# Retention on 64-row operands without a zero-padded query tile, and value compression with both block halves in one stationary tile

## The chip, the cores and the metric

The kernel runs on all 8 cores of one Trainium2 chip. Each core computes one 128-row tile of the sequence of 1024 tokens, and no core talks to another. The metric is the device time of one launch in microseconds, that of the slowest core.

## The reference

A hybrid decoder layer in float32. Two parts of it are touched here. The first is retention over 8 heads (keys of 64, values of 128), the second the value side of the block compression of the sparse attention (2 groups, value width 64, blocks of 32 tokens at a stride of 16).

```python
RET_HEADS, RET_DV, RET_DK = 8, 128, 64
...
inner = jnp.einsum('bhcd,bhsd->bhcs', qi, ki) * dmat[None]
o = (jnp.einsum('bhcs,bhse->bhce', inner, vi)
     + jnp.einsum('bhcd,bhde->bhce', qi, R) * xi[None, :, :, None])
...
idx = jnp.arange(n_cmp)[:, None] * CMP_STRIDE + jnp.arange(CMP_LEN)[None, :]
blocks = src[:, idx] + pe[:, None, :]
blocks = blocks.transpose(0, 3, 1, 2, 4).reshape(B_, G, n_cmp, CMP_LEN * d)
return jax.nn.gelu(blocks @ w1) @ w2
```

Around it stand the norms, the projections, three attention branches (compressed, selected, window), the output product, a SwiGLU FFN and the layer embeddings.

## The kernel before

A core holds its own query tile and all the keys before it. The five engines each run one fixed program, and semaphores order them; no scheduler moves anything. Weights arrive in units of 128x1024 floats by DMAs that SyncE issues (L289) into a ring of 5 places. ScalarE rounds a unit to a high part (L296), VectorE makes the low part (L304), and TensorE multiplies three times (`mm3`, L315 to L317) for float32 accuracy. Unit u+4 may be split when unit u has been used. In the order of time the phases are: the norm and the sums of past keys (0 to about 92 us), `OwnRetention`, `KeysAndValues` (from about 144 us), `Attention` (from about 236 us) and `Tail` (output product, FFN, embedding).

`OwnRetention.tensor` projects own values and the state (`rv0`, `rv1`), own queries (`rq`) and the attention's queries (`nq0`, `nq1`, `nq2`), four units each. Between these stand the steps of retention, all of them plain float32 matmuls, of which each shows as two records of PE (and two of PEld, the weight load):

- After `nq0` the queries are turned. ScalarE copies keys and queries out (L672): two heads share a tile of 128 rows, 64 rows each. VectorE copies the same queries into `q_spread` (L702, 2 copies), in which each head has 128 columns of its own and zeros in the other head's rows. GpSimd has zeroed it and `state` before (L653, L654).
- After `nq1`, the scores (L770): 4 matmuls of 256 columns, over all 128 rows. VectorE multiplies them by the decay matrix (L716, 2 products), ahead of its split of the fourth unit of `nq2`.
- After `nq2`, for each half of the heads, 2 matmuls of queries against the block-diagonal `state` (L779, 256 columns) and 4 of decayed scores against values (L783, 128 columns), into one bank. ScalarE copies the result out (L688).

In `KeysAndValues.tensor`, after the keys, stand the key compression (L1096: 32 matmuls of 96x96 weights and 132 columns), the window keys of group 0, the value compression (L1102: 16 matmuls with weights of 128 rows and 64 columns, 132 columns moving), and the window keys of group 1. The 132 columns are 2 groups of 66: 64 block starts, and the position embedding's own columns, whose result is the bias. VectorE copies that bias (L1003), ScalarE applies the GELU (L944), loads the table of Exp (L947), and copies window keys (L950).

Of the kernel before, what the change touches and what calls it, by code (L numbers as in the profile page):

```python
# [612 lines left out]
class OwnRetention:  # L613
# [5 lines left out]
    def __init__(self, K, A):  # L619
        self.K, self.A, self.nc = K, A, K.nc  # L620
        sem = K.nc.alloc_semaphore
        z = AT["z"]
        K.own_hi, K.own_lo = K.pair("own", [P, NK, P], z)
        K.nq = K.place("nq", [P, NH * DK], F32, z + 8)
        K.o = K.place("ret_o", [P, RH, RDV], F32, z + 14)
        self.v_own = K.place("rv_own", [P, DM], F32, z + 18)
        self.q_own = K.place("rq_own", [P, HALF], F32, z + 22)
        self.k_t = K.place("rk_t", [P, RP, P], F32, z + 24)
        self.q_t = K.place("rq_t", [P, RP, P], F32, z + 26)
        self.q_spread = K.place("rq_spread", [P, RP, 2, P], F32, z + 28)  # L630
        self.state = K.place("state", [P, RP, 2 * RDV], F32, z + 32)
# [4 lines left out]
        self.copied, self.zeroed, self.landed = sem("own_copied"), sem("own_zeroed"), K.t_landed[0]  # L636
        self.v_out, self.state_out, self.q_out = sem("rv_out"), sem("state_out"), sem("rq_out")
        self.turned, self.kq_out, self.spread = sem("rkq_turned"), sem("rkq_out"), sem("rq_spread_out")
# [11 lines left out]
    def gpsimd(self, pool):  # L650
        nc, K = self.nc, self.K
        pool.wait_ge(K.x_used, 2 * PAST)
        nc.gpsimd.memset(self.state[:], 0.0).then_inc(self.zeroed, 1)  # L653
        nc.gpsimd.memset(self.q_spread[:], 0.0).then_inc(self.zeroed, 1)  # L654
        for own, h in ((K.own_hi, K.h_hi), (K.own_lo, K.h_lo)):
# [28 lines left out]
    def scalar_late(self, act):  # L684
        nc, K = self.nc, self.K
        act.wait_ge(K.ret_summed, 1)
        for h in range(RH):
            nc.scalar.activation(K.o[:, h, :], K.ps[:, self.O_BANK[h // HB], (h % HB) * RDV:(h % HB + 1) * RDV], ACT.Copy,  # L688
                                 scale=K.const("xi")[:, h:h + 1]).then_inc(self.o_out, 1)

    def vector(self, dve):
        nc, K, S = self.nc, self.K, self.K.S
        for name in self.ORDER:
            a, b = units_of(S, name)
            for u in range(a, b):
                S.split_low(dve, u + S.PAIRS)
                if name == "nq1" and u == a:
                    dve.wait_ge(self.kq_out, 2)
                    q_turned = K.ps[:, self.QT_BANK, :].rearrange("p (a n) -> p a n", a=RP)
                    for e in range(2):  # L700
                        rows = slice(e * RDK, (e + 1) * RDK)
                        nc.vector.tensor_copy(self.q_spread[rows, :, e, :], q_turned[rows]).then_inc(self.spread, 1)  # L702
            if name in ("rv0", "rv1"):
                ch = int(name[-1])
                dve.wait_ge(self.zeroed, 2)
                dve.wait_ge(S.used, b)
                for pp in range(2):
                    for e in range(2):
                        rows, cols = slice(e * RDK, (e + 1) * RDK), slice(e * RDV, (e + 1) * RDV)
                        nc.vector.tensor_copy(self.state[rows, 2 * ch + pp, cols], K.ps[rows, self.STATE_BANK[ch][pp], cols])\  # L710
# [25 lines left out]
    def tensor(self, pe):  # L736
# [29 lines left out]
        pe.wait_ge(self.kq_out, 2)  # L766
        pe.wait_ge(self.spread, 2)
        pe.wait_ge(self.state_out, 8)
        for i in range(RP):
            m = nc.tensor.matmul(K.ps[:, self.SCORE_BANK[i // 2], (i % 2) * 2 * P:(i % 2 + 1) * 2 * P], self.k_t[:, i, :],  # L770
                                 flat(self.q_spread[:, i]), start=True, stop=True)
            if i % 2:
                m.then_inc(self.scored, 1)
        project_own(K, pe, "nq2", K.ps[:, self.NQ_BANK[2], :], own_hi, own_lo)
        pe.wait_ge(self.decayed, 2)
        for half in range(2):
            bank = K.ps[:, self.O_BANK[half], :]
            for i in range(2):
                nc.tensor.matmul(bank[:, i * 2 * RDV:(i + 1) * 2 * RDV], self.q_t[:, 2 * half + i, :], self.state[:, 2 * half + i, :],  # L779
                                 start=(i == 0), stop=False)  # L780
            for i in range(HB):
                h = HB * half + i
                m = nc.tensor.matmul(bank[:, i * RDV:(i + 1) * RDV], self.inner[:, h, :], self.v_own[:, h * RDV:(h + 1) * RDV],  # L783
                                     start=False, stop=(i == HB - 1))
        m.then_inc(K.ret_summed, 1)
# [8 lines left out]
class KeysAndValues:  # L794
# [6 lines left out]
    def __init__(self, K, A, ret):  # L801
# [13 lines left out]
        self.w1k = K.place("w1k", [DK, CMP_LEN, DK], F32, x + 12.75)  # L815
        self.w1v = K.place("w1v", [P, CMP_LEN // 2, DV], F32, x + 24.75)
        self.w2k, self.w2v = K.place("w2k", [DK, DK], F32, x + 28.75), K.place("w2v", [DV, DV], F32, x + 29.125)
        self.gk, self.gv = K.place("gelu_k", [DK, NG, NCMP], F32, x + 29.375), K.place("gelu_v", [DV, NG, NCMP], F32, x + 29.875)
        self.bias = K.place("pe_bias", [P, 2], F32, x + 30.375)
        self.pe_k, self.pe_v = K.place("pe_k", [DK, CMP_LEN], F32, x + 30.5), K.place("pe_v", [P, CMP_LEN // 2], F32, x + 30.75)  # L820
# [11 lines left out]
        self.loaded, self.zeroed = K.t_landed[1], sem("cmp_zeroed")  # L832
        self.biased, self.active = sem("cmp_biased"), sem("cmp_active")
        self.mapped, self.high, self.low = sem("cmp_mapped"), sem("cmp_high"), sem("cmp_low")
        self.ks_high, self.ks_low = sem("ks_high"), sem("ks_low")
# [16 lines left out]
        self.hid_k = K.ps[0:DK, self.HID_K, 0:NG * CMPN].rearrange("p (g n) -> p g n", g=NG)  # L852
        self.hid_v = K.ps[0:DV, self.HID_V, 0:NG * CMPN].rearrange("p (g n) -> p g n", g=NG)
        self.out_k = K.ps[0:DK, self.MAP_K, 0:NG * NCMP]
# [53 lines left out]
    def scalar(self, act):  # L908
# [31 lines left out]
        for g, u in enumerate(range(self.w0, self.w1)):  # L940
            S.split_high(act, u + S.PAIRS)
            act.wait_ge(self.biased, 1 + g)
            hidden, active, rows = ((self.hid_k, self.gk, DK), (self.hid_v, self.gv, DV))[g]
            nc.scalar.activation(active[:], hidden[:, :, 0:NCMP], ACT.Gelu_apprx_tanh, bias=self.bias[0:rows, g:g + 1])\  # L944
                .then_inc(self.active, 1)
            if g == NG - 1:
# [19 lines left out]
    def vector(self, dve):  # L966
# [32 lines left out]
        for g, u in enumerate(range(self.w0, self.w1)):  # L999

            hidden, rows = ((self.hid_k, DK), (self.hid_v, DV))[g]
            dve.wait_ge(self.hidden, g + 1)
            nc.vector.tensor_copy(self.bias[0:rows, g:g + 1], hidden[:, 0, NB:NB + 1]).then_inc(self.biased, 1)  # L1003
            S.split_low(dve, u + S.PAIRS)
# [23 lines left out]
    def tensor(self, pe):  # L1028
# [927 lines left out]
```

## Time and profile before

| what | value |
|---|---|
| median of 2 runs | 495.9 us (495.58 to 496.23) |
| the profiled execution | 496.62 us, with a span of 494.7 us on its slowest core |
| spans of the 8 cores | 492.6 to 494.7 us |
| granted clock of TensorE | 0.998 to 1.000 on every core |
| PE busy | 98% of the span |

The span goes from the first to the last instruction of the slowest core; 1.9 us of the profiled execution lie around it. The chain of waits follows the work that ended last back from release to release; its pieces are timed from end to end, so that a piece is what a group adds to the path. In the timeline a row is timed from its start, and a matmul's own duration overlaps the next one's.

### The profile page before, as it was taken

To read this page: it belongs to the slowest core of one execution; us is meant where nothing else is said; L and a number is where in the kernel's file an instruction comes from. 1 tells how busy PE (TensorE), PEld (TensorE's weight loads), DVE (VectorE), ACT (ScalarE), POOL (GpSimd) and SP (SyncE) were. 2 spreads that over 40 slices of the span, in tenths; PEclk is the share of its full clock that TensorE was granted. 3 is DMA by queue.
4 is the path that set the end of the run, shared out by engine and by line. 5 is a ranking of instruction groups with operands and counts; after the bars stand their busy time and mean duration, and the time that the engine had idled before them with its cause. 6 is when DMAs were issued, how large, how long until landed. Compare 5 with 4: busy or idle time off the path is not lost.

```text
span 494.7 us, 7086 instructions; the slowest of 8 cores (492.6 to 494.7 us)
## 1 busy us (share of the span) xinstructions
PE 482.7 (98%) x2592; PEld 411.0 (83%) x2592; DVE 338.0 (68%) x496; ACT 314.9 (64%) x490; POOL 70.4 (14%) x101
## 2 busy tenths in 40 slices
PE   8999999999999999999999999999999999999997
PEld 7788788898799888899788889888887778888866
DVE  2722744357762745323788897878899989999996
ACT  3773543346653401104898988989877888788884
POOL 0003300300003000000751541233201000000011
PEclk9999999999999999999999999999999999999999
DMA  7996000497994511020743234936319999999991
GB/s 205 337 324 204 2 1 1 103 293 202 286 236 177 160 42 44 1 73 0 216 127 107 107 109 139 304 141 214 106 44 291 342 337 337 328 325 344 326 320 47
DMA packets 27810, 90.34 MB, mean 183 GB/s; under 512 B 3872, under 2 KB 4512, under 8 KB 27680
## 3 DMA queue, kind: packets, MB, share of 16 engines
q1 hardware_dynamic: 27632, 89.88, 56.7%
q8 instruction: 21, 0.34, 0.3%
q14 instruction: 13, 0.11, 0.1%
q10 hardware_dynamic: 144, 0.00, 0.0%
HBM read 89.35 MB, written 0.52 MB: 182 GB/s over the span
## 4 chain that ended last, share of the span: by engine, by line
PE 80%; DMA 7%; DVE 5%; ACT 4%; issue 2%; POOL 1%; SPq 0%; DVEq 0%; ACTq 0%
PE ps L315 23%; PE ps L317 22%; PE ps L316 22%; DMA stage<-in_weights 6%; PE ps L1460 4%; PE ps L1472 2%; PE ps L1473 2%; DMA x_turned<-in_x_t 2%; ACT w_hi L296 2%; PE ps L1096 1%; DVE w_lo L304 1%; PE ps L1102 1%; DVE probs_t_lo L1395 1%; DVE kz L547 1%; POOL kz_lo L443 1%
## 5 line engine op out<-in xcount | busy, mean ns | idle before, releaser
L296 ACT ACTIVATE w_hi<-stage 128x1024 fp32r<-128x1024 f32 (+2 forms) x147 | 151.0, 1039 | 69.7 <-PE ps L317 55.7
L304 DVE TENSOR_TENSOR w_lo<-stage,w_hi 128x1024 fp32r<-128x1024 f32 (+2 forms) x147 | 175.0, 1214 | 24.3 <-ACT w_hi L296 22.1
L315 PE MATMUL ps<-w_hi,h_hi 128*128 128x512 f32 (+2 forms) x152 | 56.1, 369 | 1.1 <-DVE w_lo L304 0.8
L316 PE MATMUL ps<-w_lo,h_hi 128*128 128x512 f32 (+2 forms) x152 | 55.2, 363 | 0.0
L317 PE MATMUL ps<-w_hi,h_lo 128*128 128x512 f32 (+2 forms) x152 | 55.1, 363 | 0.0
L315 PE MATMUL ps<-w_hi,own_t_hi 128*128 128x512 f32 (+1 forms) x128 | 48.9, 382 | 0.8 <-DVE own_t_lo L1608 0.3
L317 PE MATMUL ps<-w_hi,own_t_lo 128*128 128x512 f32 (+1 forms) x128 | 48.2, 377 | 0.0
L316 PE MATMUL ps<-w_lo,own_t_hi 128*128 128x512 f32 (+1 forms) x128 | 48.2, 377 | 0.0
L1395 DVE TENSOR_TENSOR probs_t_lo<-ps,probs_t_hi 128x512 fp32r<-128x512 f32 x56 | 37.0, 686 | 7.1 <-ACT probs_t_hi L1347 6.4
L1347 ACT ACTIVATE probs_t_hi<-ps 128x512 fp32r<-128x512 f32 x56 | 32.4, 595 | 12.3 <-PE ps L1460 6.2
L1335 ACT ACTIVATE probs<-probs,least 128x640 f32<-128x640 f32 (+2 forms) x48 | 36.8, 771 | 1.9 <-DVE least L1387 1.9
L315 PE MATMUL ps<-h_hi,w_hi 128*128 128x512 f32 (+2 forms) x104 | 37.6, 362 | 0.0
L316 PE MATMUL ps<-h_lo,w_hi 128*128 128x512 f32 (+2 forms) x104 | 37.5, 360 | 0.0
L317 PE MATMUL ps<-h_hi,w_lo 128*128 128x512 f32 (+2 forms) x104 | 37.4, 360 | 0.0
L1460 PE MATMUL ps<-ident,probs 128*128 128x128 f32 x224 | 32.4, 273 | 2.1 <-DVE probs_t_lo L1395 2.1
L315 PEld LDWEIGHTS ps<-w_hi,h_hi 128*128 128x128 f32 x152 | 28.6, 188 | 6.2 <-DVE w_lo L304 1.9
L317 PEld LDWEIGHTS ps<-w_hi,h_lo 128*128 128x128 f32 x152 | 28.6, 188 | 4.5
L316 PEld LDWEIGHTS ps<-w_lo,h_hi 128*128 128x128 f32 x152 | 28.7, 189 | 3.6
L1460 PEld LDWEIGHTS ps<-ident,probs 128*128 128x128 f32 x224 | 26.2, 140 | 5.6 <-DVE probs_t_lo L1395 3.0
L315 PEld LDWEIGHTS ps<-w_hi,own_t_hi 128*128 128x128 f32 x128 | 24.1, 188 | 7.0 <-issue 1.3
L518 DVE TENSOR_TENSOR x_split_lo<-x_rows,x_split_hi 128x512 fp32r<-128x512 f32 x14 | 9.6, 691 | 27.5 <-ACT x_split_hi L464 27.5
L317 PEld LDWEIGHTS ps<-w_hi,own_t_lo 128*128 128x128 f32 x128 | 24.1, 188 | 4.5
(238 smaller groups left out, 997.6 us busy)
## 6 DMA issues: line engine op xcount, KB each, us to landing
stage<-in_weights SPq DMA_DIRECT2D x139, 512.0 KB, 13.8
x_rows<-in_x SPq DMA_DIRECT2D x8, 512.0 KB, 14.0
x_turned<-in_x_t SPq DMA_DIRECT2D x7, 512.0 KB, 11.9
stage<-in_weights SPq DMA_DIRECT2D x4, 304.0 KB, 4.3
w1k<-in_w_k SPq DMA_DIRECT2D x1, 1152.0 KB, 10.0
stage<-in_weights SPq DMA_DIRECT2D x2, 384.0 KB, 7.7
x_turned<-in_x_t SPq DMA_DIRECT2D x2, 256.0 KB, 4.9
stage<-in_weights SPq DMA_DIRECT2D x2, 256.0 KB, 5.4
```

Source lines behind the costliest of these rows:

```text
L296: self.nc.scalar.activation(self.hi[u % self.PAIRS][:, 0:self.U.width(u)], self.stage(u), ACT.Copy)\
L304: self.nc.vector.tensor_tensor(self.lo[u % self.PAIRS][:, 0:w], self.stage(u), self.hi[u % self.PAIRS][:, 0:w].bitcast(F32), ALU.subtract)\
L315: nc.tensor.matmul(out, a[0], b[0], start=start, stop=False)
L316: nc.tensor.matmul(out, a[0], b[1], start=False, stop=False)
L317: return nc.tensor.matmul(out, a[1], b[0], start=False, stop=stop)
L518: nc.vector.tensor_tensor(self.x_lo[:, n % self.SLOTS, :], self.x[:, half, t, :], self.x_hi[:, n % self.SLOTS, :].bitcast(F32), ALU.subtra ...
L1335: m = nc.scalar.activation(e[:, hh, a:a + size], e[:, hh, a:a + size], ACT.Exp, bias=self.least[:, slot, b, hh:hh + 1], scale=-1.0, accum_ ...
L1347: nc.scalar.activation(self.t_hi[:, i % 2, :], K.ps[:, 4 + i % 2, :], ACT.Copy).then_inc(self.high, 1)
L1395: nc.vector.tensor_tensor(self.t_lo[:, i % 2, :], K.ps[:, 4 + i % 2, :], self.t_hi[:, i % 2, :].bitcast(F32), ALU.subtract)\
L1460: m = nc.tensor.transpose(K.ps[:, 4 + i % 2, col:col + P], self.E[pair % 2][:, hh, a:a + P], K.ident[:])
L1472: nc.tensor.matmul(self.O, v, self.t_hi[:, i % 2, cols], start=(n == 0 and c == 0), stop=False)
L1473: m = nc.tensor.matmul(self.O, v, self.t_lo[:, i % 2, cols], start=False, stop=(n == NBATCH - 1 and c == 1))
```

## The change

Retention: `q_spread` and its zeros go, with VectorE's two copies into it. `state` loses its zero blocks and takes half the room. A head's scores and its product with the state are matmuls over 64 rows now: even heads on rows 0 to 63, odd heads on 64 to 127, in turn, and each half writes a bank of its own. The products with the state no longer stand behind the wait for the decayed scores, and the scores are released once, after all 8, not after each half.

Compression: the weights of position r of the first half block and of the second are laid side by side (128 columns), so 8 matmuls over the same 132 columns give both halves, one on rows 0 to 63 of the bank, one on 64 to 127. The halves belong to neighbouring starts: ScalarE copies the second half's rows one column further on, VectorE adds the first half, and the GELU reads that sum. The keys' compression is unchanged.

```diff
@@ OwnRetention.vector
-                    for e in range(2):
-                        rows = slice(e * RDK, (e + 1) * RDK)
-                        nc.vector.tensor_copy(self.q_spread[rows, :, e, :], q_turned[rows]).then_inc(self.spread, 1)
...
-                for half in range(2):
-                    dve.wait_ge(self.scored, half + 1)
-                    nc.vector.tensor_tensor(flat(self.inner[:, HB * half:HB * (half + 1), :]), K.ps[:, self.SCORE_BANK[half], :],
-                                            self.dmat[:, halves[half]], ALU.mult).then_inc(self.decayed, 1)
+                dve.wait_ge(self.scored, 1)
+                by_head = lambda t: t.rearrange("p (h n) -> p h n", n=P)
+                for e in range(2):
+                    nc.vector.tensor_tensor(self.inner[:, e::2, :], by_head(K.ps[:, self.SCORE_BANK[e], :]),
+                                            by_head(self.dmat[:])[:, e::2, :], ALU.mult).then_inc(self.decayed, 1)
@@ OwnRetention.tensor
-        pe.wait_ge(self.spread, 2)
         pe.wait_ge(self.state_out, 8)
+
+        key_rows = [slice(e * RDK, (e + 1) * RDK) for e in range(2)]
         for i in range(RP):
-            m = nc.tensor.matmul(K.ps[:, self.SCORE_BANK[i // 2], (i % 2) * 2 * P:(i % 2 + 1) * 2 * P], self.k_t[:, i, :],
-                                 flat(self.q_spread[:, i]), start=True, stop=True)
...
+            for e, rows in enumerate(key_rows):
+                m = nc.tensor.matmul(K.ps[:, self.SCORE_BANK[e], i * P:(i + 1) * P], self.k_t[rows, i, :], self.q_t[rows, i, :],
+                                     start=True, stop=True)
+        m.then_inc(self.scored, 1)
         project_own(K, pe, "nq2", K.ps[:, self.NQ_BANK[2], :], own_hi, own_lo)
+        for i in range(RP):
+            for e, rows in enumerate(key_rows):
+                nc.tensor.matmul(K.ps[:, self.O_BANK[e], i * RDV:(i + 1) * RDV], self.q_t[rows, i, :], self.state[rows, i, :],
+                                 start=(i == 0), stop=False)
         pe.wait_ge(self.decayed, 2)
...
@@ KeysAndValues.scalar
+            if g == 1:
+                act.wait_ge(self.hidden, 2)
+                nc.scalar.activation(self.sum_v[:], self.hid_v[DV:2 * DV, :, 1:NB + 2], ACT.Copy).then_inc(self.later_out, 1)
             act.wait_ge(self.biased, 1 + g)
...
@@ KeysAndValues.vector
+            if g == 0:
+                nc.vector.tensor_copy(self.bias[0:DK, :], self.hid_k[:, 0, NB:NB + 1]).then_inc(self.biased, 1)
+            else:
+                dve.wait_ge(self.later_out, 1)
+                nc.vector.tensor_tensor(self.sum_v[:], self.hid_v[0:DV, :, 0:NB + 1], self.sum_v[:], ALU.add).then_inc(self.biased, 1)
@@ KeysAndValues.tensor
-        for l in range(0, CMP_LEN, 2):
-            c, r = divmod(l // 2, CMP_STRIDE // 2)
-            m = nc.tensor.matmul(self.hid_v, self.w1v[:, l // 2, :], self.vc[:, :, r, c:c + CMPN], start=(l == 0), stop=(l == CMP_LEN - 2))
+        for r in range(CMP_STRIDE // 2):
+            m = nc.tensor.matmul(self.hid_v, self.w1v[:, r, :], self.vc[:, :, r, 0:CMPN], start=(r == 0), stop=(r == CMP_STRIDE // 2 - 1))
```

The rest of the diff drops the two memsets, their semaphores and the waits on them, renumbers O_BANK in ScalarE's copies, writes `state` without column blocks, and lays the weights out on the host.

On TensorE, behind the last unit of `nq2` (`w_hi`, `h_hi` and the like are operands of the three-fold products; the rows after are the `values` projection):

```order
 L317 MATMUL ps<-w_hi_75,h_lo 128x512
-L779 MATMUL ps<-state,rq_t 128x256 x2
-L783 MATMUL ps<-rv_own,inner 128x128 x4
-L779 MATMUL ps<-state,rq_t 128x256 x2
-L783 MATMUL ps<-rv_own,inner 128x128 x4
+L769 MATMUL ps<-state,rq_t 128x128 x8
+L775 MATMUL ps<-rv_own,inner 128x128 x8
 L315 MATMUL ps<-h_hi,w_hi_76 128x384
```

The four products with the state become eight of half the width, and they all stand ahead of the eight with the values.

On TensorE, between the window keys of group 0 and of group 1:

```order
 L316 MATMUL ps<-h_lo,w_hi_76 96x320
 L317 MATMUL ps<-h_hi,w_lo_80 96x320
-L1102 MATMUL ps<-vc,w1v 64x132 x16
+L1100 MATMUL ps<-vc,w1v 128x132 x8
 L315 MATMUL ps<-h_hi,w_hi_77 96x320
 L316 MATMUL ps<-h_lo,w_hi_77 96x320
```

Half of the matmuls go, and the result takes 128 rows.

On VectorE, from the last low part of `nq1` to the fourth unit of `nq2` (`w_lo` is a low part):

```order
 L304 TENSOR_TENSOR w_lo_79<-stage_59,w_hi_75 128x1024
-L702 COPY rq_spread<-ps 64x4x128 x2
 L304 TENSOR_TENSOR w_lo_80<-stage_55,w_hi_76 128x1024
 L304 TENSOR_TENSOR w_lo_81<-stage_56,w_hi_77 128x1024
 L304 TENSOR_TENSOR w_lo_82<-stage_57,w_hi_78 128x1024
-L716 TENSOR_TENSOR inner<-ps,dmat 128x512 x2
+L707 TENSOR_TENSOR inner<-ps,dmat 128x4x128 x2
 L304 TENSOR_TENSOR w_lo_79<-stage_58,w_hi_75 128x1024
```

The two copies ahead of three of `nq2`'s low parts go; the decay products stand where they stood.

## Rows read from the trace of the kernel before

**Rows 1.** The page: span, busy time and the chain's shares

```profile
span 494.7 us, 7086 instructions; the slowest of 8 cores (492.6 to 494.7 us)
...
PE 482.7 (98%) x2592; PEld 411.0 (83%) x2592; DVE 338.0 (68%) x496; ACT 314.9 (64%) x490; POOL 70.4 (14%) x101
...
PE 80%; DMA 7%; DVE 5%; ACT 4%; issue 2%; POOL 1%; SPq 0%; DVEq 0%; ACTq 0%
```

**Rows 2.** Chain of waits at retention (start us, us, what)

```profile
133.25 1.79 PE ps L770 x8
135.04 0.23 PE ps L315
...
139.16 0.35 PE ps L315
...
140.68 0.86 PE ps L779 x4
141.54 0.89 PE ps L783 x8
142.44 0.87 PE ps L779 x4
143.30 0.89 PE ps L783 x8
```

**Rows 3.** Chain of waits at the two compressions

```profile
206.99 7.26 PE ps L1096 x64
...
221.24 3.77 PE ps L1102 x32
225.01 0.32 PE ps L315
225.33 0.15 PE ps L316
```

**Rows 4.** Timeline, matmuls of 192 and 256 columns (start us, us, engine, [idle before <-releaser])

```profile
307.27 0.25 PE L315 MATMUL ps<-kw_hi,nq_split_hi 96*128 96x192 f32 x1
307.36 0.28 PE L316 MATMUL ps<-kw_lo,nq_split_hi 96*128 96x192 f32 x1
307.47 0.28 PE L317 MATMUL ps<-kw_hi,nq_split_lo 96*128 96x192 f32 x1
307.58 0.30 PE L1472 MATMUL ps<-probs_t_hi,v_win 128*128 128x256 f32 x1
```

**Rows 5.** Timeline, matmuls with small weights

```profile
233.20 0.44 PE L1122 MATMUL ps<-w2v,gelu_v 64*63 64x64 f32 x4
```

**Rows 6.** Timeline of DVE and ACT between nq1 and the values

```profile
131.56 1.41 DVE L702 COPY rq_spread<-ps 64x512 f32<-64x512 f32 x2
133.01 3.50 DVE L304 TENSOR_TENSOR w_lo<-stage,w_hi 128x1024 fp32r<-128x1024 f32 x3
134.08 1.06 ACT L296 ACTIVATE w_hi<-stage 128x1024 fp32r<-128x1024 f32 x1 [0.25 <-DMA stage<-in_weights]
135.67 1.66 ACT L296 ACTIVATE w_hi<-stage 128x1024 fp32r<-128x1024 f32 x2
136.53 1.29 DVE L716 TENSOR_TENSOR inner<-ps,dmat 128x512 f32<-128x512 f32 x2
139.01 0.19 PEld L315 LDWEIGHTS ps<-w_hi,h_hi 128*128 128x128 f32 x1 [0.27 <-DVE w_lo L304]
```

**Rows 7.** Timeline of DVE and ACT around the value compression's end

```profile
222.57 1.04 ACT L296 ACTIVATE w_hi<-stage 128x1024 fp32r<-128x1024 f32 x1
225.23 0.36 ACT L944 ACTIVATE gelu_v<-ps,pe_bias 64x126 f32<-64x126 f32 x1 [1.62 <-DVE pe_bias L1003]
232.21 0.89 DVE L1008 TENSOR_TENSOR kw<-ps,rstd_row 96x320 f32<-96x320 f32 x2 [5.88 <-PE ps L317]
```

**Rows 8.** Windows: stretch, busy us of PE, PEld, DVE, ACT, POOL, clock, DMA share, GB/s

```profile
360.00:365.00 5.00, 4.40 (x35) 3.99 (x34) 4.67 (x9) 3.72 (x8) 0.00 (x0) 1.00 0.00 0
...
405.00:440.00 35.00, 35.00 (x159) 28.77 (x158) 32.84 (x31) 27.95 (x29) 0.00 (x0) 1.00 1.00 331
```

More of the change, by code:

```diff
@@ L629, in __init__ @@
         self.q_t = K.place("rq_t", [P, RP, P], F32, z + 26)
-        self.q_spread = K.place("rq_spread", [P, RP, 2, P], F32, z + 28)
-        self.state = K.place("state", [P, RP, 2 * RDV], F32, z + 32)
+        self.state = K.place("state", [P, RP, RDV], F32, z + 32)
         self.dmat = K.place("dmat", [P, RH * P], F32, z + 36)
@@ L635, in __init__ @@
                                           (("gn_stats", [P, RH, 6], 0), ("gn_mv", [P, RH, 2], 192), ("gn_rstd", [P, RH], 256)))
-        self.copied, self.zeroed, self.landed = sem("own_copied"), sem("own_zeroed"), K.t_landed[0]
+        self.copied, self.landed = sem("own_copied"), K.t_landed[0]
         self.v_out, self.state_out, self.q_out = sem("rv_out"), sem("state_out"), sem("rq_out")
-        self.turned, self.kq_out, self.spread = sem("rkq_turned"), sem("rkq_out"), sem("rq_spread_out")
+        self.turned, self.kq_out = sem("rkq_turned"), sem("rkq_out")
         self.scored, self.decayed, self.o_out = sem("ret_scored"), sem("ret_decayed"), sem("ret_o_out")
@@ L652, in gpsimd @@
         pool.wait_ge(K.x_used, 2 * PAST)
-        nc.gpsimd.memset(self.state[:], 0.0).then_inc(self.zeroed, 1)
-        nc.gpsimd.memset(self.q_spread[:], 0.0).then_inc(self.zeroed, 1)
         for own, h in ((K.own_hi, K.h_hi), (K.own_lo, K.h_lo)):
@@ L687, in scalar_late @@
         for h in range(RH):
-            nc.scalar.activation(K.o[:, h, :], K.ps[:, self.O_BANK[h // HB], (h % HB) * RDV:(h % HB + 1) * RDV], ACT.Copy,
+            nc.scalar.activation(K.o[:, h, :], K.ps[:, self.O_BANK[h % 2], (h // 2) * RDV:(h // 2 + 1) * RDV], ACT.Copy,
                                  scale=K.const("xi")[:, h:h + 1]).then_inc(self.o_out, 1)
@@ L709, in vector @@
                         rows, cols = slice(e * RDK, (e + 1) * RDK), slice(e * RDV, (e + 1) * RDV)
-                        nc.vector.tensor_copy(self.state[rows, 2 * ch + pp, cols], K.ps[rows, self.STATE_BANK[ch][pp], cols])\
+                        nc.vector.tensor_copy(self.state[rows, 2 * ch + pp, :], K.ps[rows, self.STATE_BANK[ch][pp], cols])\
                             .then_inc(self.state_out, 1)
@@ L766, in tensor @@
         pe.wait_ge(self.kq_out, 2)
-        pe.wait_ge(self.spread, 2)
         pe.wait_ge(self.state_out, 8)
+        key_rows = [slice(e * RDK, (e + 1) * RDK) for e in range(2)]
         for i in range(RP):
-            m = nc.tensor.matmul(K.ps[:, self.SCORE_BANK[i // 2], (i % 2) * 2 * P:(i % 2 + 1) * 2 * P], self.k_t[:, i, :],
-                                 flat(self.q_spread[:, i]), start=True, stop=True)
-            if i % 2:
-                m.then_inc(self.scored, 1)
+            for e, rows in enumerate(key_rows):
+                m = nc.tensor.matmul(K.ps[:, self.SCORE_BANK[e], i * P:(i + 1) * P], self.k_t[rows, i, :], self.q_t[rows, i, :],
+                                     start=True, stop=True)
+        m.then_inc(self.scored, 1)
         project_own(K, pe, "nq2", K.ps[:, self.NQ_BANK[2], :], own_hi, own_lo)
+        for i in range(RP):
+            for e, rows in enumerate(key_rows):
+                nc.tensor.matmul(K.ps[:, self.O_BANK[e], i * RDV:(i + 1) * RDV], self.q_t[rows, i, :], self.state[rows, i, :],
+                                 start=(i == 0), stop=False)
         pe.wait_ge(self.decayed, 2)
[L776 to L784, printed above, removed]
+        for e in range(2):
+            for i in range(RP):
+                h = 2 * i + e
+                m = nc.tensor.matmul(K.ps[:, self.O_BANK[e], i * RDV:(i + 1) * RDV], self.inner[:, h, :], self.v_own[:, h * RDV:(h + 1) * RDV],
+                                     start=False, stop=(i == RP - 1))
         m.then_inc(K.ret_summed, 1)
@@ L815, in __init__ @@
         self.w1k = K.place("w1k", [DK, CMP_LEN, DK], F32, x + 12.75)
-        self.w1v = K.place("w1v", [P, CMP_LEN // 2, DV], F32, x + 24.75)
+        self.w1v = K.place("w1v", [P, CMP_STRIDE // 2, 2 * DV], F32, x + 24.75)
         self.w2k, self.w2v = K.place("w2k", [DK, DK], F32, x + 28.75), K.place("w2v", [DV, DV], F32, x + 29.125)
         self.gk, self.gv = K.place("gelu_k", [DK, NG, NCMP], F32, x + 29.375), K.place("gelu_v", [DV, NG, NCMP], F32, x + 29.875)
-        self.bias = K.place("pe_bias", [P, 2], F32, x + 30.375)
+        self.bias = K.place("pe_bias", [P, 1], F32, x + 30.375)
+        self.sum_v = K.place("hidden_v", [DV, NG, NB + 1], F32, x + 30.875)
         self.pe_k, self.pe_v = K.place("pe_k", [DK, CMP_LEN], F32, x + 30.5), K.place("pe_v", [P, CMP_LEN // 2], F32, x + 30.75)
@@ L833, in __init__ @@
         self.biased, self.active = sem("cmp_biased"), sem("cmp_active")
+        self.later_out = sem("cmp_later_half_out")
         self.mapped, self.high, self.low = sem("cmp_mapped"), sem("cmp_high"), sem("cmp_low")
@@ L852, in __init__ @@
         self.hid_k = K.ps[0:DK, self.HID_K, 0:NG * CMPN].rearrange("p (g n) -> p g n", g=NG)
-        self.hid_v = K.ps[0:DV, self.HID_V, 0:NG * CMPN].rearrange("p (g n) -> p g n", g=NG)
+        self.hid_v = K.ps[:, self.HID_V, 0:NG * CMPN].rearrange("p (g n) -> p g n", g=NG)
         self.out_k = K.ps[0:DK, self.MAP_K, 0:NG * NCMP]
@@ L941, in scalar @@
             S.split_high(act, u + S.PAIRS)
+            if g == 1:
+                act.wait_ge(self.hidden, 2)
+                nc.scalar.activation(self.sum_v[:], self.hid_v[DV:2 * DV, :, 1:NB + 2], ACT.Copy).then_inc(self.later_out, 1)
             act.wait_ge(self.biased, 1 + g)
-            hidden, active, rows = ((self.hid_k, self.gk, DK), (self.hid_v, self.gv, DV))[g]
-            nc.scalar.activation(active[:], hidden[:, :, 0:NCMP], ACT.Gelu_apprx_tanh, bias=self.bias[0:rows, g:g + 1])\
-                .then_inc(self.active, 1)
+            hidden, active, bias = ((self.hid_k, self.gk, self.bias[0:DK, :]), (self.sum_v, self.gv, self.sum_v[:, 0, NB:NB + 1]))[g]
+            nc.scalar.activation(active[:], hidden[:, :, 0:NCMP], ACT.Gelu_apprx_tanh, bias=bias).then_inc(self.active, 1)
             if g == NG - 1:
@@ L1934 @@
     shared["w1_k"] = np.ascontiguousarray(w1.transpose(1, 0, 2))
-    w1 = np.asarray(inputs["cmp_w1_v"])[0].reshape(CMP_LEN // 2, 2 * DV, DV)
-    shared["w1_v"] = np.ascontiguousarray(w1.transpose(1, 0, 2))
+    w1 = np.asarray(inputs["cmp_w1_v"])[0].reshape(2, CMP_STRIDE // 2, 2 * DV, DV)
+    shared["w1_v"] = np.ascontiguousarray(w1.transpose(2, 1, 0, 3).reshape(2 * DV, CMP_STRIDE // 2, 2 * DV))
     shared["pe_k"] = np.ascontiguousarray(np.asarray(inputs["cmp_pe_k"])[0].T)
```

6 lines of the change are left out of this document (removed).

## The prediction

> **What bounds the kernel now.** I read the page first. PE is busy for 98% of a span of 494.7 us, PE holds 80% of the chain that ended last, and VectorE and ScalarE are busy for two thirds of the span [rows 1]. So an edit pays where it shortens PE's own stream, and for that the chain of waits in order of time is the next view: its pieces run from end to end, so that the steps add up. At retention it shows 1.79 us for the scores (8 records), 0.86 and 0.87 us for the products with the state, and 0.89 us for each set of 8 records with the values [rows 2]. At the compressions it shows 7.26 us for 64 records of keys and 3.77 us for 32 of values [rows 3]. All of it is on PE's path and PE waits for nobody there, with one exception: ahead of the last unit of `nq2` it waits for VectorE's low part [rows 6], and the product there adds 0.35 us to the chain where its neighbours add 0.23 [rows 2]. What is cut elsewhere in these stretches reaches the end, if nothing else becomes late.
>
> **The compression, worked out.** Before: 3.77 us, and the first product behind adds 0.32 us where one of its shape adds 0.15 [rows 3]. One record with 132 columns costs 7.26/64 = 0.113 us where the weights are 96 wide [rows 3]; 32 of them would be 3.63, so the values lose 0.14 us going in and 0.17 coming out. Both losses stand only where the weights are 64 columns wide. So the old total is 3.77 + 0.17 = 3.94 us. After: 8 matmuls are 16 records over the same 132 columns, now with weights of the full 128 columns, at 0.113: 1.81 us, and no losses, since the weights before, in and behind the step are then all wider than 64. That is 2.13 us less. Bounds: if both losses stayed (0.31), 1.82 less; if the wider weights cost as much as the records of 192 columns show, 0.11 us each [rows 4], nothing changes, as 0.113 is above that. For the two losses the Trainium skill, TensorEngine Tiling (Array Packing), Key Properties, has the rule that changing the tiling mode drains the engine. By that rule, the trace agrees at this step, with 0.14 and 0.17 us; and the same rule speaks against the other half of this change, which enters and leaves a 64-row mode twice.
>
> **What hangs on the compression's result.** ScalarE gets a copy of 64 rows by 130 columns and VectorE an addition in place of a copy of one column. I price the ScalarE copy like the GELU on 64x126, 0.36 us [rows 7], and the addition below that. The result is ready 1.96 us after 221.24 less the losses, at about 223.1. ScalarE is busy with a split until 223.61 [rows 7], so copy, addition and GELU end near 224.7, before the GELU ended until now (225.59). Its reader comes after the 16 products of the window keys' two halves, whose end VectorE awaits at 232.21 [rows 7], or near 230.1 in the new order. Cover is over 5 us, so these edits cost nothing; without it they would cost about 0.7 us. VectorE's one split that stands behind the addition has the same cover.
>
> **Retention, the price of one record.** The trace of before has no matmul that runs on half of the rows while another has the other half. It bounds it. From above: 128 columns cost 0.89/8 = 0.111 us a record [rows 2], and nothing overlaps; 16 records are 1.78 us. From below: the two halves overlap wholly, so that 8 matmuls take 9 steps of 0.111 = 1.0 us. Between them: PE has shown that it can start a pair of weight load and matmul faster than 0.111, where both are small: four records of 64 columns last 0.44 us together, the last of them 0.22 us by its kind's duration, so they start 0.22/3 = 0.073 us apart [rows 5]. I take that as the pace of two alternating halves: 16 x 0.073 = 1.17 us. The change of mode I price like the one in the compression, 0.31 us for in and out (bound from below 0). So a step of 16 records takes 1.48 us in the forecast, 2.09 if nothing overlaps, 1.0 at best.
>
> **Products with the state.** Before 0.86 + 0.87 = 1.73 us [rows 2]. After: 1.48, which is 0.25 less (0.36 more if nothing overlaps, 0.73 less at best). The 16 records with the values keep their 1.78 us and only stand together. Moved ahead of the wait for the decayed scores, the products gain nothing more: those are done at 137.82 [rows 6], and PE gets there at 140.68 [rows 2].
>
> **Scores.** Before 1.79 us. After 1.48, 0.31 less; but here the gain runs into the wait for VectorE. The order on VectorE is three low parts, the two decay products, then the low part that PE awaits. The two copies into `q_spread` (1.41 us) go, yet the three low parts can't all move up by that, since ScalarE's high parts set them: the third's ends at 134.08 + 1.06 = 135.14, held by its DMA [rows 6], so its low part (3.50/3 = 1.17 us, 1.2 with what they overlap) ends at 136.4 in place of 136.51. The decay products follow for 1.29 us, and the awaited low part comes about 0.12 us earlier than now. PE, at the last unit of `nq2` 0.31 us sooner, waits there longer. So of the scores' gain 0.12 us is left. If nothing overlaps, the scores take 2.09 us, 0.30 more, of which the 0.12 of the old wait is paid back: 0.18 more. The single release of the scores costs nothing: they end near 134.7 and VectorE comes to them at 136.4.
>
> **The rest.** The memsets (GpSimd, idle before them) and the waits on them are off the path. The splits of the `values` units have slack of several microseconds, as PE takes them one unit at a time from 143 us on. Behind the compression PE sets the pace again, and the window keys, the queries and the attention move as one.
>
> **Sum.** -2.13 (compression) - 0.12 (scores) - 0.25 (state) = -2.50 us. Against the profiled execution of 496.62 us (span 494.7 and 1.9 around it) that is 494.1; that execution lies 0.7 above the median of the runs, 495.9, and from the median it is 493.4 us. About 2%, 9.9 us, is what a measurement of this kernel can tell from no change, so this stays well inside.
>
> **Rival 1: the halves take turns, no overlap.** The records of 192 columns speak for it. Where a product of 320 columns adds 0.15 us to the chain [rows 3], 192 columns should add 0.15 x 192/320 = 0.09. The first of them does, the next two take 0.11 (307.36 to 307.47 to 307.58) [rows 4]. Something other than the columns asks for 0.11 us there, and I read it as the load of 128-wide weights. Weights on 64 rows are still 128 wide here. Then the sum is -2.13 + 0.18 + 0.36 = -1.59: 494.3 us. For the forecast and against this speaks that loads for different halves touch different rows. The Trainium skill, TensorE: Matmul & The Clock Gate, LDWEIGHTS, says that a load takes P/1.2 ns, where P is its columns and not its rows; 128 columns would be 107 ns, 16 loads 1.71 us if they line up, which is an estimate from that page and close to this rival's 1.78. Against that estimate stands the Trainium skill, TensorEngine Tiling (Array Packing), Key Properties: different tiles load and multiply in parallel. No row here decides between them.
>
> **Rival 2: the tail gives nothing back.** From 405 to 440 us the DMA share is 1.00 at 331 GB/s [rows 8]. Were the weight stream set by its bytes from a start that doesn't move, the end would stay: 495.9 us. Against it: from 360 to 365 the queues carry nothing [rows 8], so the stream starts when the attention's end frees its places, and moves with it.
>
> **Rival 3, slower: each turn from one half to the other costs a change of mode.** In 8 matmuls in turn there are 7 turns; at the 0.16 us that one way costs in the compression, each step of 16 records is 2.09 + 1.1 = 3.2 us. Scores then add 1.3 us, the state 1.5, and with -2.13 the sum is +0.6: 496.5 us. It decides from about 0.11 us a turn on. Against it speaks that both halves are one mode.
>
> **Rival 4: whole overlap and free changes of mode.** State -0.73, scores still -0.12 by VectorE's wait, compression -2.13: -2.98, 492.9 us.
>
> **How the numbers follow.** The forecast has 0.44, rival 1 0.30, rival 2 0.08, rival 3 0.07, rival 4 0.11. The cases lie between 492.9 and 496.5; with 0.5 to 0.9 us for a run's scatter (0.65 between the two runs shown) and for slack that I don't see, 492.0 to 495.6 holds all but the slower rival and most of rival 2. None of them comes near 9.9 us: 0.98 for within 2%, 0.01 for each side.
>
> **What would show it.** In the changed kernel's chain: L1100 x16 at 1.8 us and the L315 behind it at 0.15; L763 x16 and L769 x16 at about 1.5 us each with their entries and exits (1.8 and more is rival 1, 3 is rival 3); in the timeline, records of L769 that start 0.07 us apart, not 0.11; a longer wait of L315 for VectorE at the last unit of `nq2`, near 138.9 us; L775 x16 still 1.78; the tail's stages 2.5 us earlier, each as long as before. The forecast is wrong if the shift at 146 us is not some 0.4 us, at 236 us not some 2.5, or if it shrinks on the way to the end.

## The result, and the profile after

The changed kernel takes 493.77 us (median of 11 runs, 493.02 to 495.21) against 496.16 us of the kernel before beside it (10 runs). The ratio is 0.9952, with a 95% interval from 0.9939 to 0.9965: 2.4 us less, where 2.5 was forecast. It is a sure gain and far inside 2%. In a few executions of every kernel one die runs at a lower granted clock (0.87 and 0.92 in one of the changed kernel's, 534.2 us); neither the ratios nor the last column of the table below count those.

The page of the changed kernel:

```profile
span 491.4 us, 7082 instructions; the slowest of 8 cores (489.4 to 491.4 us)
...
PE 479.3 (98%) x2592; PEld 407.9 (83%) x2592; DVE 337.1 (69%) x494; ACT 315.2 (64%) x491; POOL 68.0 (14%) x99
```

PE is as full as before, and its count of records is the same 2592. The spans of the slowest cores differ by 3.3 us, but those are two different cores of two executions; the medians of the eight spans, 493.2 and 491.0, differ by 2.2, near the timed 2.4.

The chain of waits of the changed kernel at retention, and further down at the compressions (start us, us, what), which answers to [rows 2, 3]:

```profile
126.97 6.81 DMA stage<-in_weights
133.78 0.02 issue
133.80 1.07 ACT w_hi L296
134.87 0.02 issue
134.90 0.03 DVE w_lo L304
134.93 1.22 issue
136.16 1.29 DVE inner L707 x2
137.44 1.14 DVE w_lo L304
138.59 0.04 issue
138.63 0.50 PE ps L315
...
140.30 1.09 PE ps L769 x16
141.40 1.98 PE ps L775 x16
...
206.16 7.26 PE ps L1095 x64
...
220.41 1.81 PE ps L1100 x16
222.23 0.15 PE ps L315
```

Read the compression first. 3.77 us with 0.32 behind has become 1.81 with 0.15 behind. Then the state. PE is said here to be in the 64-row mode while it multiplies over half of the rows; the time that the first records of such a step lose is the way in, the time that the first ones behind it lose is the way out. The 16 records with the state take 1.09 us, and the 16 with the values take 1.98 where they took 1.78, since the way out falls to them. Together 3.07 in place of 3.51. The scores are not in the chain. It goes round them: a unit's DMA, ScalarE's high part, VectorE's decay products (the 1.22 us that the view calls issue hold VectorE's low part of that unit), the low part behind, and only then PE.

The same place in the timeline of the changed kernel (start us, us, engine), which answers to [rows 6]:

```profile
131.99 0.39 PE L317 MATMUL ps<-w_hi,h_lo 128*128 128x512 f32 x1
132.31 0.97 PEld L763 LDWEIGHTS ps<-rq_t,rk_t 64*128 64x128 f32 x16 [0.36 <-issue]
132.31 1.16 PE L763 MATMUL ps<-rq_t,rk_t 64*128 64x128 f32 x16
...
133.40 0.50 PE L315 MATMUL ps<-w_hi,h_hi 128*128 128x512 f32 x1
...
133.74 0.40 PE L316 MATMUL ps<-w_lo,h_hi 128*128 128x512 f32 x1
...
133.80 1.06 ACT L296 ACTIVATE w_hi<-stage 128x1024 fp32r<-128x1024 f32 x1 [1.22 <-DMA stage<-in_weights]
...
134.90 1.23 DVE L304 TENSOR_TENSOR w_lo<-stage,w_hi 128x1024 fp32r<-128x1024 f32 x1 [1.06 <-ACT w_hi L296]
...
136.16 1.29 DVE L707 TENSOR_TENSOR inner<-ps,dmat 128x512 f32<-128x512 f32 x2
...
137.36 3.33 DVE L304 TENSOR_TENSOR w_lo<-stage,w_hi 128x1024 fp32r<-128x1024 f32 x4
...
138.63 0.50 PE L315 MATMUL ps<-w_hi,h_hi 128*128 128x512 f32 x1 [0.79 <-DVE w_lo L304]
```

Three starts of PE price the score step. From L317 to L316 it is 133.74 - 131.99 = 1.75 us, where two neighbours alone take 0.46: 1.29 us, 0.50 less than the 1.79 of before. What was saved there PE spends waiting: 0.79 us at the last unit of `nq2`.

To compare kernels without the luck of one core, the table takes the first start of four groups of PE on each of the 8 cores of a trace, and the median over the cores of the distance to the next (us). The wait is PE's for VectorE between the scores and the values. The last column is of another kind: each execution has a span for each of its 8 cores, the median of them is taken, and the median of that over the executions is compared with that of the kernel before on the same chip. It is steadier than the slowest core, of which the metric is made, but it is not the metric.

```text
kernel                     scores to   keys' to values'  values' to    from there   wait, median  median core,
                           keys' comp. compression       cmp. mapping  to the end   of 8 cores    us less
before                     73.95       14.3              12.0          261.05       0.15
changed                    73.5        14.2              10.0          261.2        0.6
  the same, second time    73.6        14.25             10.0          261.05       0.65          2.25
compression only           74.0        14.3              10.0          261.3        0.2           1.5
retention only             73.75       14.3              12.1          260.95       0.75          0.25
decay products later       72.9        14.25             10.0          261.0        0.0           3.3
  the same, second time    72.55       14.2              10.0          261.05       0.0           3.3
before, decay pr. later    73.55       14.4              12.0          260.9        0.0           0.5
state early                72.2        14.25             10.0          261.05       0.0           3.7
both                       72.1        14.25             10.0          261.2        0.0           4.0
scores twice               73.4        14.2              10.0          261.75       0.0           2.0
```

A gain of 2.0 us stands in the third column, 0.35 to 0.45 in the first, and some 0.1 in the second, where the way into the mode of 64-wide weights falls (14.34 and 14.25 us when the starts are read to the ns). The stretch to the end gives nothing back that stands out of its own scatter: between the kernels it runs from 260.9 to 261.3 us, with 261.75 once.

### The profile page after: what moved, and what is told of

It reads as the page before. It is cut to its first block, busy times and chain, and to the rows that moved or that the text cites. A ratio compares the mean times of both kernels' runs of the same rounds, so it can differ in the third digit from the quotient of the medians.

```text
span 491.4 us, 7082 instructions; the slowest of 8 cores (489.4 to 491.4 us)
## 1 busy us (share of the span) xinstructions
PE 479.3 (98%) x2592; PEld 407.9 (83%) x2592; DVE 337.1 (69%) x494; ACT 315.2 (64%) x491; POOL 68.0 (14%) x99
## 4 chain that ended last, share of the span: by engine, by line
PE 81%; DVE 6%; DMA 4%; ACT 4%; issue 2%; POOL 1%; SPq 0%; DVEq 0%; ACTq 0%
PE ps L315 23%; PE ps L317 23%; PE ps L316 23%; PE ps L1458 4%; DMA stage<-in_weights 3%; PE ps L1470 2%; PE ps L1471 2%; DVE w_lo L304 2%; DMA x_turned<-in_x_t 2%; PE ps L1095 1%; ACT w_hi L296 1%; DVE probs_t_lo L1393 1%; DVE kz L547 1%; POOL kz_lo L443 1%; ACT probs_t_hi L1345 0%
## 5 line engine op out<-in xcount | busy, mean ns | idle before, releaser
L316 PE MATMUL ps<-w_lo,h_hi 128*128 128x512 f32 (+2 forms) x152 | 55.3, 364 | 0.0
L317 PE MATMUL ps<-w_hi,h_lo 128*128 128x512 f32 (+2 forms) x152 | 55.1, 362 | 0.0
L317 PE MATMUL ps<-w_hi,own_t_lo 128*128 128x512 f32 (+1 forms) x128 | 48.2, 376 | 0.0
L316 PE MATMUL ps<-w_lo,own_t_hi 128*128 128x512 f32 (+1 forms) x128 | 48.2, 376 | 0.0
L316 PE MATMUL ps<-h_lo,w_hi 128*128 128x512 f32 (+2 forms) x104 | 37.5, 360 | 0.0
L317 PE MATMUL ps<-h_hi,w_lo 128*128 128x512 f32 (+2 forms) x104 | 37.4, 360 | 0.0
L317 PEld LDWEIGHTS ps<-w_hi,h_lo 128*128 128x128 f32 x152 | 28.6, 188 | 4.6
L316 PEld LDWEIGHTS ps<-w_lo,h_hi 128*128 128x128 f32 x152 | 28.7, 188 | 3.5
L317 PEld LDWEIGHTS ps<-w_hi,own_t_lo 128*128 128x128 f32 x128 | 24.1, 188 | 4.5
```

What stands on the lines that cost most here:

```text
L316: nc.tensor.matmul(out, a[0], b[1], start=False, stop=False)
L317: return nc.tensor.matmul(out, a[1], b[0], start=False, stop=stop)
```

## The experiments

### The change again, and each half of it alone

The kernel of the change, then it with the retention parts of the diff taken back, then with the compression parts taken back. Of the last, the core is:

```diff
 # retention only: the compression of before
-        for r in range(CMP_STRIDE // 2):
-            m = nc.tensor.matmul(self.hid_v, self.w1v[:, r, :], self.vc[:, :, r, 0:CMPN], start=(r == 0), stop=(r == CMP_STRIDE // 2 - 1))
+        for l in range(0, CMP_LEN, 2):
...
```

> The changed kernel again, beside its parts on one chip. The account of its trace (theory): the compression gives 2.1 us, the products with the state 0.4, the scores nothing, since PE then waits at the last unit of nq2. So the ratio to before should be 0.995 (2.5 us of 496). Rival (the scores' 0.5 us reach the end too): 0.994, 3.0 us.

> The compression in the new form, retention as before. Theory: it is worth 2.13 us by itself, 1.81 for 16 records in place of 3.77, and 0.17 at the first product behind, all of it reaching the end: ratio 0.9957. Rival (the two parts lean on each other, so that one alone gives less than its share): under 1.5 us. In the trace: 16 records in 1.81 us, the next product 0.15.

> Retention in the new form, the compression as before. Theory: the two steps of 16 records take 1.29 us each with their changes of mode; the products with the state give 0.44 us, the scores' 0.5 us are lost in the wait for the low part of nq2's last unit, so 0.4 us in all, a ratio of 0.9990 to 0.9993. Rival (both gains reach the end): 0.94 us, 0.9981.

Ratios to before, five rounds on one chip: 0.9954 (0.9936 to 0.9972) for the change, 0.9964 (0.9944 to 0.9985) for the compression, 0.9991 (0.9976 to 1.0006) for retention. That is 2.3, 1.8 and 0.4 us; the parts add up to the whole, and retention alone can't be told from no change by its time. Nor do these intervals exclude any of the three rivals. The table says the same with less noise: 2.0 us where the compression stands, in the kernels that have it and in no other; 0.35 to 0.45 us and 0.2 where retention stands. By the median core the whole gives 2.25 us (95% interval by resampling the executions 2.1 to 2.5), so 3.0 is out, and retention alone 0.25 (0 to 0.6), so 0.94 is out. The compression alone gives 1.5 (1.15 to 1.75), less than the 2.1 of its own place in the trace: that place is shortened in full without the retention's edits, but that all of it reaches the end in that kernel is not shown. The trace of the compression alone, its chain of waits:

```profile
221.00 1.81 PE ps L1108 x16
222.82 0.15 PE ps L315
```

### Does the pace come from two halves that overlap?

```diff
-        for i in range(RP):
-            for e, rows in enumerate(key_rows):
+        for e, rows in enumerate(key_rows):
+            for i in range(RP):
```

for the scores and for the state: four matmuls on one half of the rows, then four on the other.

> The changed kernel with the 64-row matmuls not in turn: the four of the even heads, then the four of the odd ones, for the scores and for the state. Theory (the fast pace of 0.052 us a record comes from the two halves overlapping, and needs neighbours on different halves): 0.107 to 0.111 us a record, with one place of overlap in the middle, 1.7 to 1.8 us for 16 records and 2.1 to 2.2 with the changes of mode. Rival (a matmul over 64 rows is quicker by itself, whatever its neighbour): still 0.052 us a record and 1.29 us a step.

Chain of waits and timeline of this kernel, at the state:

```profile
142.12 1.64 PE ps L769 x16
...
142.05 1.71 PE L769 MATMUL ps<-state,rq_t 64*128 64x128 f32 x16
```

1.64 us where the change in turn has 1.09, so it is the overlap and not the 64 rows as such. With the 0.20 of the way out it is 1.84, under the 2.1 to 2.2 expected. The miss has its reason in the windows of the same records (stretch, its length, busy us of PE and of PEld with the records that touch it, clock, DMA share, GB/s):

```profile
142.04:142.60 0.56, 0.55 (x4) 0.55 (x5) 1.00 0.90 184
142.60:142.94 0.34, 0.34 (x9) 0.34 (x8) 1.00 1.15 253
142.94:143.50 0.56, 0.56 (x11) 0.56 (x7) 1.00 0.74 176
```

4 records touch the first 0.56 us and 9 the next 0.34 (by their starts 4, then 7, then 5), in which two streams run beside each other: the second half starts right behind the fifth of the first half's eight records and doesn't wait for it to end. The rest runs at 0.11 us a record.

### What a change of mode costs

The state and value products by halves of the head pairs, so that PE goes into the 64-row mode and out once more:

```diff
+        for part in (range(0, RP // 2), range(RP // 2, RP)):
+            for i in part:
...
```

> The changed kernel with the state and value products by halves: 8 records over 64 rows, 8 over 128, and the same again. Same matmuls, one more way in and one more out. Theory (each way in costs 0.26 us and each way out 0.20, whatever stands between): the 32 records take 3.53 us in place of 3.07, from the first start of L769's group to the first product of the values' projection. Rival (the cost is of the pipeline's filling on the first alternation only, or hides behind the values' loads): under 3.2 us.

Its chain of waits:

```profile
141.09 0.65 PE ps L770 x8
141.73 1.09 PE ps L777 x8
142.82 0.65 PE ps L770 x8
143.47 1.09 PE ps L777 x8
```

3.48 us for the 32 records in place of 3.07: 0.41 for one more way in and out. The theory asked for 3.53, the rival for under 3.2. The cost is per change. What the theory had too large is the way in: 16 records of one stay take 1.09 us and 8 take 0.65, so 8 more records add 0.44 and 0.21 is left for the way in, not 0.26; the way out is again 1.09 - 0.89 = 0.20 [rows 2].

### Are the scores free?

```diff
-        for i in range(RP):
+        for i in [*range(RP), *range(RP)]:
             for e, rows in enumerate(key_rows):
                 m = nc.tensor.matmul(K.ps[:, self.SCORE_BANK[e], i * P:(i + 1) * P], self.k_t[rows, i, :], self.q_t[rows, i, :],
```

> The changed kernel with the 16 score records made twice; the second round writes the same banks again. Theory (PE waits 0.3 to 0.8 us, a median of 0.6, at the last unit of nq2, so what stands ahead of it is partly free): 0.83 us more work on PE, 0.1 to 0.4 us more time, the wait gone. Rival (the scores are on the path for their full length): 0.83 us more and the wait as before.

The score step's piece of the chain is now 1.99 us for 32 records, 0.90 more than 1.09 for 16:

```profile
133.28 1.99 PE ps L763 x32
135.27 0.43 PE ps L315
```

The ratio to before is 0.9958 (0.9938 to 0.9978), beside 0.9952 and 0.9954 for the change. In the table the stretch from the scores to the key compression is 73.4 us, not longer than the change's 73.5, and PE's wait for the last unit of `nq2` is gone (0.18 us on one core, nothing on seven). By the median core this kernel is 2.0 us below before, the change 2.25 on another chip. The rival, 0.83 us more and the wait as before, is out; the 0.1 to 0.4 us that the theory asked for can't be told from nothing here. So up to 0.9 us ahead of that unit costs little, and 0.5 us saved there bring little.

### The compression with the records of before and the weights of after

```diff
-        for r in range(CMP_STRIDE // 2):
+        for r in [*range(CMP_STRIDE // 2), *range(CMP_STRIDE // 2)]:
             m = nc.tensor.matmul(self.hid_v, self.w1v[:, r, :], self.vc[:, :, r, 0:CMPN], ...
```

> The changed kernel with the 8 matmuls of the value compression made twice, the second round starting the bank anew: as many records as before the change, 32, over the same 132 columns, but with weights of 128 columns in place of 64. Theory (of the 2.13 us the halved count gives 1.81 and the change of mode that is gone 0.31): 3.62 us for 32 records and 0.15 for the product behind. Rival (64-wide weights cost nothing extra; the gain is the count alone): 3.77 and 0.32 as before, or 128-wide loads that cost more than 0.113 a record.

Its chain of waits, beside the 3.77 and 0.32 of before [rows 3]:

```profile
221.98 3.63 PE ps L1100 x32
225.61 0.15 PE ps L315
```

So of 2.13 us, 1.82 come from the halved count (3.63 to 1.81) and 0.31 from the mode that PE no longer enters, as the theory has it. It was timed too seldom for a ratio, so this rests on the trace.

### VectorE's order at that wait

The decay products go behind the low part of `nq2`'s last unit:

```diff
                 S.split_low(dve, u + S.PAIRS)
+                if name == "nq2" and u == a:
+                    dve.wait_ge(self.landed, AFTER_X + 16)
+                    dve.wait_ge(self.scored, 1)
...
-            if name == "nq1":
...
```

> The changed kernel with VectorE's two decay products (1.29 us) put behind the low part of nq2's last unit instead of ahead of it. Theory: PE's wait of 0.3 to 0.8 us there ends up to 1.29 us sooner and goes, and the products are ready before PE has done the 16 records with the state: 0.5 to 0.8 us less than the changed kernel, ratio to before 0.9935. Rival 1 (the wait is for the weights' DMA, which has VectorE idle before as well): under 0.2 us less. Rival 2 (the products become late themselves): PE waits for them ahead of the 16 records with the values, and nothing is gained.

> The changed kernel with the decay products later, once more, beside the two that go further. About 3.4 us under before, 0.993.

Ratio 0.9928 (0.9900 to 0.9956) in five rounds, and 0.9951 (0.9926 to 0.9975) in three, on another chip. Both intervals hold the change's 0.9952 and 0.9954, so the ratio alone doesn't prove it. The traces do for the step: 72.9 and 72.55 us in the first column against 73.5 and 73.6, and no core waits at that unit. So does the median core, 1.05 us (0.5 to 1.25) below the change in the same rounds. The second measurement's 2.4 us under before is short of the 3.4 that its text named, which its interval (1.2 to 3.7) still holds; the median core has 3.3. Its timeline:

```profile
135.82 3.31 ACT L296 ACTIVATE w_hi<-stage 128x1024 fp32r<-128x1024 f32 x4
136.90 1.23 DVE L304 TENSOR_TENSOR w_lo<-stage,w_hi 128x1024 fp32r<-128x1024 f32 x1 [0.30 <-ACT w_hi L296]
...
138.16 1.29 DVE L699 TENSOR_TENSOR inner<-ps,dmat 128x512 f32<-128x512 f32 x2
...
140.85 2.05 PE L775 MATMUL ps<-rv_own,inner 128*128 128x128 f32 x16
```

The products end at 139.45, and their reader, the records with the values, starts at 140.85: the wait was VectorE's order and neither the DMA's nor now the products'. Waits for the weights' DMA do stand elsewhere in `nq2`: on core 1 PE waits 1.53 us at an earlier unit, whose landing is late. They come and go from core to core in every kernel, and may be part of the scatter.

> The kernel before (old retention, old compression) with the decay products behind the low part of nq2's last unit. Theory (that order, and not the old scores, is what PE waits for): the wait before had a median of 0.15 us, so 0.1 to 0.3 us less than before, ratio 0.9995. Rival (the order is worth its 0.8 to 1.0 us with any scores): 0.998.

The same edit in the kernel before: its stretch is 73.55 us in place of 73.95, 0.4 less, a bit more than expected and less than the 0.6 and 0.95 that it gives with the new scores. But its time came out longer, ratio 1.0020 (1.0002 to 1.0038). The spans show where the two part: over the executions the median core is 0.5 us shorter than before (492.95 against 493.45), as the trace has it, and the slowest core 0.7 us longer (495.2 against 494.5). So the step is shorter, and the slowest core of an execution is later all the same; why stays open.

### The state's products ahead of nq2

They need only the queries and the state, as the scores do, so one stay in the 64-row mode can serve both:

```diff
+        for i in range(RP):
+            for e, rows in enumerate(key_rows):
+                nc.tensor.matmul(K.ps[:, self.O_BANK[e], i * RDV:(i + 1) * RDV], self.q_t[rows, i, :], self.state[rows, i, :],
+                                 start=(i == 0), stop=False)
         project_own(K, pe, "nq2", K.ps[:, self.NQ_BANK[2], :], own_hi, own_lo)
...
```

> The changed kernel with the 16 records with the state right behind the 16 scores, ahead of nq2, and the decay products as in the changed kernel. Theory: one pair of changes of mode goes (0.46 us), and 0.83 us of work moves to where PE waited 0.6 us for VectorE: 0.46 + 0.6 = about 1.0 us less than the changed kernel, 3.4 under before, 0.993. Rival (at that place PE is held by the weights' DMA and waits the less the later it comes, but pays the work in full): only the 0.46.

> Both: state products right behind the scores, decay products behind the low part. Theory: the wait can be filled or removed, not both, so against the decay products alone only the change of mode is left, 0.46 us: 3.8 to 3.9 us under before, 0.992. Rival (PE waits for the decay products, since nothing stands between nq2 and the values any more): no better than c3.

(The c3 of the second text is the first of these two kernels.) Ratios 0.9946 (0.9929 to 0.9963) and 0.9938 (0.9919 to 0.9958), both short of the 0.993 and 0.992 named, which the intervals still hold; in the table 1.3 and 1.4 us less than the change in the first column. The first was expected at 1.0, so more than its rival's 0.46 and a bit more than the theory. Between the two only 0.1 us is left there, as filling the wait and removing it are two ways to the same gain. PE waits for nothing in that stretch on any core of the second, so its rival's mechanism is out, though by time it can't be told from the first. The chain of waits of the second:

```profile
133.11 1.09 PE ps L763 x16
134.20 0.89 PE ps L768 x16
135.09 0.43 PE ps L315
...
140.78 1.78 PE ps L775 x16
```

32 records over 64 rows cost 1.09 + 0.89 + 0.20 (0.43 less 0.23) = 2.18 us with one way in and one out, where two separate steps cost 2 x 1.29 = 2.58. The values' records are back at 1.78. The 0.40 agrees with the second way in and out that was added above. The kernel with both edits has the lowest ratio of those three rounds, but its interval overlaps the change's. That it beats the kernel before is shown by time; that it beats the changed one stands on the traces and on the median core, 4.0 us below before (3.7 to 4.3) where the change has 2.25 (2.1 to 2.5), on another chip.

## Why the prediction was right, and where it was not

- **The compression, 2.13 us.** 3.94 us became 1.81 with 0.15 behind; 1.82 of it the count and 0.31 the mode, each as the prediction had it. The edits on ScalarE and VectorE cost nothing: the copy (L938), the addition (L1002) and the GELU (L941) end at 223.91, and the product that reads them starts at 230.25.

```profile
222.81 0.28 ACT L938 ACTIVATE hidden_v<-ps 64x130 f32<-64x130 f32 x1
...
223.19 0.29 DVE L1002 TENSOR_TENSOR hidden_v<-ps,hidden_v 64x130 f32<-64x130 f32 x1 [0.83 <-ACT hidden_v L938]
...
223.51 0.40 ACT L941 ACTIVATE gelu_v<-hidden_v 64x126 f32<-64x126 f32 x1 [0.42 <-DVE hidden_v L1002]
...
230.25 0.44 PE L1120 MATMUL ps<-w2v,gelu_v 64*63 64x64 f32 x4
```

- **The pace of a 64-row record.** 0.073 us, taken from four small matmuls, was the wrong row. The two halves overlap wholly, as rival 4 had it: the 16 records last 1.16 us and the last of them 0.27, so that 0.89 us lie between the first start and the last, 0.21 for the first pair and 0.112 for each of the six steps after it. Two records per 0.112, 0.056 each. Rival 4, with a chance of 0.11, had the overlap right, but it counted nine steps where there are eight, and it had the changes of mode free beside it, which they are not.
- **The change of mode, 0.31 us in and out.** It was priced from the 64-column mode. The extra way in and out measured 0.41, and so did the one that was taken away, 0.40. The two errors (too slow a pace by 0.3, too cheap a change of mode by 0.1) partly cancel: a step cost 0.89 + 0.40 = 1.29 us, not 1.48, and the state gave 0.44, not 0.25.
- **The scores, 0.12 us left of their gain.** The kind of step was right: the gain runs into VectorE's order and becomes a longer wait. The size left was nothing or less: from the scores to the state's first record the median over the cores is 7.6 us before and 7.7 after. The prediction has the awaited low part 0.12 us earlier, by the rows of one core, on which the old wait cost 0.12 us (0.35 less 0.23) [rows 2]. Over the eight cores that wait is between nothing and 0.71 us before and between nothing and 0.80 after, and its median grows by 0.45, about what the scores save. On the profiled core the awaited unit came at 138.6 us, near the 138.9 named.
- **The tail gives nothing back** was ruled out as it said: 261.05 and 261.2 us from the mapping to the end. The signs that the prediction named hold less neatly. By the median over the cores the changed kernel is 0.6 us earlier at the values' projection, 2.7 at the mapping and 2.3 at the end; in its second trace 0.7, 2.8 and 2.6. So the shift shrinks by 0.2 to 0.5 us behind the mapping, which is about the tail's scatter.
- **Rival 1, loads that line up,** fell. PEld's 16 records last 0.97 us, of which the last 0.19, so they start within 0.78, 0.05 each: the loads of the two halves go beside each other too. The Trainium skill, TensorE: Matmul & The Clock Gate, Part 3: Packing small matmuls, says that matmuls of different row groups run at the same time with starts a few ns apart, and the trace agrees by its 0.056 us for a record where one half alone needs 0.11. What held the records of 192 columns to 0.11 us [rows 4] was not tried.
- **Rival 3, a price for each turn,** fell with it: 0.056 us a record leaves no room for one.
- **The sum.** -2.13, -0.44 and about 0 make -2.6; measured were 2.4 by time (1.7 to 3.0), 2.2 by the spans. The compression's term is right with its mechanism. That the forecast's retention, -0.37, also lies near the -0.44 is in part luck: the pace, the change of mode and what is left of the scores were each off, and not all one way.

## What to carry to other kernels

Put matmuls that use only half of the rows in turn on both halves, each with a bank of its own: here a pair then costs one (0.112 us); and gather all such work in one stay, since each way in and out costs 0.4 us here. Where a matmul's weights fill half of the columns, two sets side by side halve the count, if the results can be shifted and added afterwards on engines that have time. Before an edit in PE's stream is priced, look for the next wait behind it: up to that wait's supplier, the gain is only slack, and moving work on the supplier's engine can be worth more than the edit. Here the move gave 0.6 to 1.05 us, the whole of the retention's edits 0.2 to 0.45.

## What the hardware showed that was not expected

Two streams on different halves don't need to be neighbours to overlap: with four matmuls of one half ahead of four of the other, the step took 1.64 us, not the 1.99 that it would be one after the other (16 x 0.112 and 0.20 for the way in, which is the 1.09 of the change less the 0.89 of 16 records that follow in the same mode). And the way out is paid by whoever comes next: the values' records rose from 1.78 to 1.98 us with no edit of their own but their place.
